# Experts' first product of a hybrid encoder, tiles 0 to 47 of each layer: high weights stream the high and low activations in one 512-column matmul

**Profiler page.** The page is one execution under the profiler, slowest core; times in us unless marked ns, Lnnn a source line. Parts: engine busy times, 40 slices in busy tenths (PEclk is TensorE's granted clock), DMA queues, the critical chain, the costliest instruction groups (busy, mean ns, idle before and its releaser), DMA issues.

```text
span 2123.3 us, 45776 instructions
## 1 busy us (share of the span) xinstructions
PE 2081.3 (98%) x14192; PEld 1905.9 (90%) x14192; DVE 1508.9 (71%) x3391; ACT 1295.1 (61%) x2621; POOL 1033.7 (49%) x831
## 2 busy tenths in 40 slices
PE   7999899999999999999999999999999999999998
PEld 6989789999999988888899888999999998888886
DVE  5776449947888577777767672599388885777776
ACT  7765565577777544444477775656777774444444
POOL 6751578887777400000067448788877772000000
PEclk9999999999999999999999999999999999999999
DMA  5520245554444565555634225455544445555654
GB/s 171 167 71 10 100 159 180 177 179 163 155 156 153 191 195 193 193 192 193 194 134 162 87 90 188 158 179 178 179 156 152 157 158 193 194 195 190 194 192 148
DMA packets 94160, 343.65 MB, mean 162 GB/s; under 512 B 10720, under 2 KB 10784, under 8 KB 93696
## 3 DMA queue, kind: packets, MB, share of 16 engines
q1 hardware_dynamic: 92880, 338.21, 48.0%
q0 software_dynamic: 912, 4.07, 0.6%
q10 hardware_dynamic: 288, 0.34, 0.1%
HBM read 341.53 MB, written 1.05 MB: 161 GB/s over the span
## 4 chain that ended last, share of the span: by engine, by line
PE 83%; POOL 8%; issue 5%; ACT 2%; DVE 1%; DMA 1%; POOLq 0%; DVEq 0%; ACTq 0%
PE bank L375 81%; POOL w_lo L1978 8%; ACT w_hi L1570 1%; DMA small<-in_ssd_d 0%; PE bank L555 0%; ACT arena L1570 0%; DVE arena L1134 0%; PE bank L477 0%; ACT arena L1597 0%; PE bank L767 0%; POOL small L1971 0%; PE bank L637 0%; DMA ring<-in_norm_final 0%; PE bank L409 0%; ACT arena L1800 0%
## 5 line engine op out<-in xcount | busy, mean ns | idle before, releaser
L1978 POOL TENSOR_TENSOR w_lo<-ring,w_hi 128x512 fp32r<-128x512 f32 x744 | 948.1, 1299 | 615.7 <-ACT w_hi L1570 606.6
L1570 ACT ACTIVATE w_hi<-ring 128x512 fp32r<-128x512 f32 x1280 | 800.3, 629 | 514.5 <-PE bank L375 504.6
L375 PE MATMUL bank<-hT,w_hi 128*128 128x256 f32 (+1 forms) x5152 | 980.8, 290 | 6.1 <-POOL w_lo L1978 3.8
L375 PEld LDWEIGHTS bank<-hT,w_hi 128*128 128x128 f32 x5152 | 809.2, 191 | 20.9 <-POOL w_lo L1978 5.0
L375 PE MATMUL bank<-hT,w_lo 128*128 128x256 f32 x2688 | 758.8, 283 | 0.0
L1036 DVE TENSOR_TENSOR w_lo<-ring,w_hi 128x512 fp32r<-128x512 f32 x536 | 378.0, 705 | 197.1 <-ACT w_hi L1570 191.3
L375 PEld LDWEIGHTS bank<-hT,w_lo 128*128 128x128 f32 x2688 | 514.4, 191 | 0.0
L375 PE MATMUL bank<-w_hi,p_ag_hi 128*128 128x512 f32 x1024 | 398.4, 389 | 0.0
L375 PE MATMUL bank<-w_lo,p_ag_hi 128*128 128x512 f32 x1024 | 398.4, 389 | 0.0
L375 PE MATMUL bank<-w_hi,p_ag_lo 128*128 128x512 f32 x1024 | 398.3, 389 | 0.0
L375 PEld LDWEIGHTS bank<-w_lo,p_ag_hi 128*128 128x128 f32 x1024 | 192.2, 188 | 40.0
(11 more groups left out here) (261 smaller groups left out, 1861.9 us busy)
## 6 DMA issues: line engine op xcount, KB each, us to landing
ring<-in_peer_u SPq DMA_DIRECT2D x256, 512.0 KB, 3.5
ring<-in_peer_v SPq DMA_DIRECT2D x256, 512.0 KB, 4.3
ring<-in_peer_wq SPq DMA_DIRECT2D x32, 512.0 KB, 3.5
ring<-in_gdn_qkv SPq DMA_DIRECT2D x24, 512.0 KB, 3.5
ring<-in_ssd_xbc SPq DMA_DIRECT2D x24, 512.0 KB, 3.5
ring<-in_ssd_z SPq DMA_DIRECT2D x16, 512.0 KB, 3.5
ring<-in_ssd_out SPq DMA_DIRECT2D x16, 512.0 KB, 3.5
ring<-in_gdn_z SPq DMA_DIRECT2D x8, 512.0 KB, 3.5
```

The costliest lines, as they stand in the source:

```text
L375: return pe.matmul(o, w, r, start=first, stop=last)
L1570: return act.activation(o, i, ACT.Copy, scale=scale)
L1978: pool.tensor_tensor(w_part[1][:, s, :], ring[:, n % RING, hf * 512:(hf + 1) * 512], w_part[0][:, s, :].bitcast(F32), ALU.subtract).then_i ...
```

**Old kernel.**

| | us |
|---|---|
| median of three runs | 2124.67 (2124.58 to 2124.94) |
| the profiled execution | 2125.05 |
| its span in the profile | 2123.3 |
| PE busy | 2081.3 (98% of the span) |
| DVE busy | 1508.9 (71%) |
| ACT busy | 1295.1 (61%) |
| POOL busy | 1033.7 (49%) |

**Task.**

```python
def _peer(h, w_q, sub_keys, u_tab, v_tab):
    q = (ht @ w_q).reshape(n_tok, PEER_HEADS, 2, PEER_HALF)
    s = jnp.einsum('thpd,hpkd->thpk', q, sub_keys)
    s_top, i_top = lax.top_k(s, PEER_TOPK)
    cand = (s_top[:, :, 0, :, None] + s_top[:, :, 1, None, :]).reshape(...)
    cand_id = (i_top[:, :, 0, :, None] * PEER_NKEYS + i_top[:, :, 1, None, :]).reshape(...)
    best, pos = lax.top_k(cand, PEER_TOPK)
    expert = jnp.take_along_axis(cand_id, pos, axis=-1)
    gate = jax.nn.softmax(best, axis=-1)
    ...
    act = jax.nn.gelu(jnp.einsum('thkd,td->thk', u_tab[eb], xb), approximate=False) * gb
    return jnp.einsum('thk,thkd->td', act, v_tab[eb])
```

**Change tried.** For tiles 0 to 47 (`WIDE` = 48) PE calls `wide_columns`, which was `wide_query` and serves the queries already. For each block one matmul of 512 columns has the high weights and both parts of the activations, so that columns 0 to 255 of the bank receive high by high and columns 256 to 511 high by low; one matmul of 256 columns adds low by high to the first half. The two halves of the bank are then added: ACT copies the second half to SBUF (`p_T`, which is free at that time), DVE adds it to the first half in PSUM (`sum_tile`), and ACT takes the GELU, two tiles later than the copy. Wide tiles go round banks 0 to 3, and the pairs of `in_pairs` use banks 4, 5 and 7 in place of 2 to 5, in groups of 3, 3 and 2 pairs in place of 4 and 4. The 48 `sum_tile` of a layer stand at fixed places in DVE's program: `spend` counts down by a number of nanoseconds given beside each group of operations and places one for every 2300. The exponential comes after tile 39, the turn after tile 51. Some semaphores of the two layers are shared now, with counts of 1 and 2.

```diff
-EXP_AT, TURN_AT = 36, 48
+WIDE, EXP_AT, TURN_AT = 48, 40, 52
+TOPK_PER_TILE, TOPK_AHEAD = 2300, 8300
...
+            def wide_hidden(lyr, i, n, it=0):
+                if i >= 4:
+                    pe.wait_ge(SEM["p_gelu"], it * 4 + (P * lyr + i - 3))
+                wide_columns(i % 4, n, it, 8)
...
                 for i in range(4):
+                    wide_hidden(lyr, i, n0 + i)
+                with pe.Fori(0, WIDE // 4 - 1) as it:
+                    for i in range(4, 8):
+                        wide_hidden(lyr, i, n0 + i, it)
+                for i in range(WIDE, TURN_AT):
                     hidden(lyr, i, n0 + i)
...
-            def top16(rows4):
+            def top16(rows4, spend, ns):
                 link(all_four(lambda v, top, idx: dve.max(top[:, 0:8], v)))
+                spend(ns)
                 all_four(lambda v, top, idx: dve.max_index(idx[:, 0:8], top[:, 0:8], v))
+                spend(ns + 330)
...
+                def sum_tile(i):
+                    dve.wait_ge(SEM["p_low"], WIDE * lyr + i + 1)
+                    v = PS[i % 4][:, 0:T]
+                    dve.tensor_tensor(v, v, p_T[:, i % 4, :], ALU.add).then_inc(SEM["p_sum"], 1)
+
+                def spend(ns):
+                    ahead[0] -= ns
+                    while ahead[0] <= 0 and summed[0] < WIDE:
+                        sum_tile(summed[0])
+                        summed[0] += 1
+                        ahead[0] += TOPK_PER_TILE
...
+                    spend(690 * len(heads))
...
+                def wide_gelu(i, it=0):
+                    act.wait_ge(SEM["p_sum"], it * 4 + (WIDE * lyr + i + 1))
+                    act.activation(row_of(i, it), PS[i % 4][:, 0:T], ACT.Gelu).then_inc(SEM["p_gelu"], 1)
+
+                def wide(i, it=0):
+                    split_half(n0 + i + 2, 0, it, 8)
+                    act.wait_ge(half_used, it * 8 + 2 * (n0 + i + 1))
+                    copy(p_T[:, i % 4, :], PS[i % 4][:, T:2 * T]).then_inc(SEM["p_low"], 1)
+                    split_half(n0 + i + 2, 1, it, 8)
+                    if i >= 2:
+                        wide_gelu(i - 2, it)
```

More of the change, by code:

```diff
@@ L821, in first_queries, with wide_columns @@
                 by_low_raw(1, 1)
-            def wide_query(bank, n):
+            def wide_columns(bank, n, it=0, step=0):
                 for hf in range(2):
-                    s = half(n, hf)
+                    s = half(n, hf, it, step)
                     for kk in range(KD // 2):
@@ L886, in experts @@
                 last.then_inc(SEM["p_Tps"], 1)
-                with pe.Fori(0, (EARLY - TURN_AT) // 4) as it:
-                    for i in range(TURN_AT, TURN_AT + 4):
-                        hidden(lyr, i, n0 + i, it, 4)
+                for i in range(TURN_AT, EARLY):
+                    hidden(lyr, i, n0 + i)
                 def maps4(it, q, first):
@@ L1390, in route @@
                     dve.wait_ge(SEM["p_s"], 8 * lyr + g + 1)
-                    last = top16([(p_s[:, t, hp, :], p_top[:, t, hp, :], p_idx[:, t, hp, :])
-                                  for hp in range(first_head, first_head + 4)])
-                link(last)
+                    top16([(p_s[:, t, hp, :], p_top[:, t, hp, :], p_idx[:, t, hp, :])
+                           for hp in range(first_head, first_head + 4)], spend, 1120)
                 link(dve.tensor_copy(flat(p_idxf, "t h k"), flat(p_idx, "t h k")))
@@ L1403, in route @@
                                            first[:, hs].to_broadcast(grid), second[:, hs].to_broadcast(grid), ALU.add))
+                    spend(2700)
                 for r0 in range(0, NT * PH, 4):
-                    last = top16([(p_cand[:, r, :], p_best[:, r, :], p_pos[:, r, :]) for r in range(r0, r0 + 4)])
-                link(last)
+                    top16([(p_cand[:, r, :], p_best[:, r, :], p_pos[:, r, :]) for r in range(r0, r0 + 4)], spend, 1660)
                 dve.tensor_tensor(p_gate, p_best, p_best[:, :, 0:1].to_broadcast([P, NT * PH, TOPK]),
@@ L1412, in route @@
                 link(dve.tensor_copy(flat(p_abf, "e h k"), flat(p_ab, "e h k")))
+                spend(4200)
                 link(dve.tensor_copy(lane_in_bank, const[:, C_IOTA, 0:TOPK]))
@@ L1430, in route @@
                     names = idx[:, :, e, :].rearrange("p h (o k) -> p h o k", o=1)
-                    for h0 in (0, NT * PH // 2):
+                    for h0 in (range(0, 6, 2), range(6, 12, 2), range(12, 16, 2)):
                         in_pairs(h0, lambda h, hs: dve.tensor_tensor(pair_in_bank(h), place[:, hs].to_broadcast(full), lane.to_broadcast(full), ALU.is_equal))
@@ L1434, in route @@
                         in_pairs(h0, lambda h, hs: dve.tensor_reduce(p_key[:, e, hs], hot[:, hs], AX.X, ALU.add))
+                spend(TOPK_PER_TILE * WIDE)
                 dve.wait_ge(SEM["p_exd"], lyr + 1)
```

99 lines of the change are left out of this document (54 added, 45 removed).

**After the run.** The edit cost 1.3% of the run time.

The changed kernel takes 2152.32 us (median of four runs, 2152.03 to 2155.8), the kernel before 2124.62 in four runs beside it: a ratio of 1.0132, 95% interval 1.0120 to 1.0144. The profiled execution took 2152.38, with a span of 2150.6 against 2123.3. It is slower by 27.3 us of span, and by 27.7 on the medians; the forecast was 27.0.

The account below looks back on a forecast made before the run. PE was taken to bound the tiles, with DVE serial after tile 47: 11.2 us lost plus 2.3 for the clock is 13.5 a layer, 27.0 in both, so 2151.7 us on the median; range 2139 to 2163.

Parts of the forecast that it names:

- T: Time at which PE has started all of tile 47; forecast 2.6 us earlier than before in a layer.
- first stall: PE at the turn, after its four narrow tiles, waits for `p_key`: 4.7 us.
- second stall: PE ahead of tile 58, after ACT waits for `p_Tsb`: 9.1 us in a layer.
- the walk: DVE's serial path after tile 47: `p_key` at T + 16.2, `p_Tsb` T + 39.9, tile 58 T + 43.4; 11.2 us lost per layer.
- Part 1: PE's wide tiles 0 to 47: 0.353 us a block, saving 0.055 us a tile, 2.6 us in a layer.
- Part 2: ACT and POOL in wide tiles: ACT's idle 1.3 us covers the 0.38 us copy; small stall at the exponential cancels.
- Part 5: PE's throttled clock after the second stall: 2.3 us in a layer, half of 4.6.
- the 3.27 us ahead of the first memset: DVE idle time behind `p_key`, an unknown term: may go (-3.3) or come again ahead of the third memset (+3.3).
- A (hidden): Rival: work behind tile 47 is hidden if DVE's path shrinks by 15 us, leaving part 1's gain, 2119.5; chance 0.05.
- B: Rival, less slow: no clock price and no idle time before the memset, 2140.5; chance 0.10.
- C, uneven wide tiles: Rival, slower: PE-ACT-DVE chain makes wide tiles uneven, or ACT delays POOL; 0.1 us a tile, 2161; chance 0.10.
- D, no gain by the wide form: Rival: PE's wide tiles still take 2.88 us each, giving 2156.9; chance 0.10.

Follow-up runs that it names:

- second trace: The changed kernel run once more with the same code, for another trace: 2149.24 us in one run.
- 2800 in place of 2300: Changed kernel with one DVE sum for every 2800 counted nanoseconds of the search instead of 2300: 2126.23 us, ratio 1.0001 to the kernel before.
- The written-out loop: Changed kernel with ACT's eight tiles behind the exponential written out instead of looped, nothing else: 2149.55 us, ratio 1.0108 to the kernel before.
- the kernel with a busy PE: Changed kernel plus 20 idle 512-column matmuls ahead of the turn and 28 ahead of tile 58 in each layer: 2149.75 us, ratio 1.0113.
- the kernel with narrow matmuls: Changed kernel with the old three matmuls per block in tiles 0 to 47, ACT's copy and DVE's sum kept: 2159.12 us, ratio 1.0153.
- the two with the loop written out at 2800: Kernel at 2800 per sum with ACT's eight tiles written out: 2120.34 us; the same with 4096 fill columns moved behind sums 22 to 29: 2119.79 us.
- the one without sums: Changed kernel without DVE's 48 sums in a layer, ACT's GELU taking the first half alone: 2120.58 us, ratio 0.9976.

**Why the forecast held, step by step.**

The forecast of 2151.7 and the measured 2152.3 agree better than the steps do, and better than two executions of the changed kernel: its second trace has a span 3.1 us shorter and loses 11.8 and 11.2 us in the layers. That the sum came within 1 us is luck; that the loss is that large and lies behind tile 47 is not. Per layer, from the changed kernel's first trace:

| step | forecast | measured |
|---|---|---|
| 1. wide block | 0.353 us | 0.347 or 0.353, by the execution |
| T against before | -2.6 | -1.9 / -1.6 |
| 4. 48th sum | T + 1.5 | T + 1.7 |
| `p_key` | T + 16.2 | T + 16.7 |
| first stall | 4.7 | 5.1 |
| tile 52 | T + 17.0 | T + 18.5 |
| `p_Tsb` | T + 39.9 | T + 39.4 |
| ACT's wait | 10 | 6.5 |
| second stall | 9.1 | 5.0 / 6.1 |
| tile 58 | T + 43.4 | T + 42.8 |
| 5. clock behind it | 2.3 | 1.6 / 2.1 |
| sum | 13.5 | 13.0 / 13.7 |

**Right: the bound, and the walk.** That DVE would be paced by PE and serial behind tile 47 is shown by its 33 waits of 42 tiles, and by 2800 in place of 2300, which alone takes the loss away. The lengths of the path came from rows of before, and in five traces with DVE's work in the order of the change, both layers of each, T to tile 58 is 42.6 to 42.9 us, whatever happened to clock, pace and tile form. What PE does meanwhile does not enter it.

**Right in sum, wrong in parts: T.** Part 1 took the saving from the query stretch as 0.055 us a tile. In these tiles it is that or twice that, 2.6 or 5.1 us in a layer; the query stretch had happened to run at the slow one of the two paces. The Trainium skill (TensorE: Matmul & The Clock Gate, Back-to-back issue gap) has 2.5 ns above the columns for a warm matmul taken by itself; by the traces one matmul and one weight load fewer save 6.7 or 13.3 ns a block. Part 2 let the exponential's stall cancel. It did not: 1.96 and 1.86 for 0.79 us, and in layer 0 a granted clock of 0.50 behind it. PE of the changed kernel there:

```profile
431.00:432.00 1.00, 1.00 (x5) 0.70 0.24 16
432.00:433.00 1.00, 1.00 (x5) 0.50 0.64 135
433.00:434.00 1.00, 1.00 (x5) 0.50 0.91 373
434.00:435.00 1.00, 1.00 (x5) 0.59 0.00 0
```

Layer 0: 5.1 gained in 48 tiles at the fast pace, less 1.2 and 1.7 for stall and clock and 0.3 for the late block at the fifth tile, leaves 1.9, and 1.9 was measured. Two mis-sized terms, of opposite signs. The written-out loop shows the second: without the middle load T was 3.5 us earlier in layer 0, where the slow clock went too, and 1.8 in layer 1.

**Wrong without consequence: the stalls.** The second stall of layer 0 was 4 us shorter than forecast because tiles 52 to 57 came late, by 0.5 with `p_key`, 0.9 at the turn and some 2 us by the clock behind the first stall, and the path was 0.6 shorter. I had written that the first stall's clock falls inside the second and costs nothing; it does, and so it must be taken off the second stall, which I forgot. The time is set by where tile 58 starts, not by how long PE stood ahead of it.

**The clock.** Part 5 took 2.3, and 1.6 and 2.1 came. Its reading of the earlier trace rows was a little long: 0.79 from 233 to 234 puts the end of the slow clock near 233.4, not 233.8, and half of that stretch is 2.1. That this price is paid behind tile 58 and not behind the turn is shown by the kernel with a busy PE.

**Inside the path.** `p_key` to `p_Tsb` took 22.7 us, where I had 23.7. The forecast let the 3.27 us ahead of the first memset go or come a second time. It could do neither: such idle time stands ahead of every memset and grows with its length, 0.11 us ahead of the third (768 columns) and 3.27 ahead of the first, in every trace that has it. The third memset follows with those 0.11, and the CAST of line 1450, 1.32 us before, takes 0.29 as line 1481.

**The rivals.** A (hidden) had the right condition: to make it hold, the 21 pair operations had to leave the path, and then the time was 2120 to 2126, where it had 2119.5. The path that A rests on is 38.4 us by the walk's own T + 1.5 and T + 39.9, not 39.2; 37.7 was measured. B fell by the two rows with 3.27 and 0.50. C, uneven wide tiles, is excluded by a pace that holds to 0.1% over 90 us; its other half, ACT delaying POOL, came true at one place, the stall at the exponential, where PE waits for POOL and 1.2 us more are lost. D, no gain by the wide form, is excluded by the pace of the blocks and by the kernel with narrow matmuls.

**What to carry to other kernels.**

Work that is tied to another engine's progress takes that engine's pace; count what stands behind the last tie, since that becomes serial, and set the distance of the ties from measured durations, not from the numbers that the program carries. Here 2300 counted nanoseconds were about 2.0 us; 2800 are, on the same scale, 2.4, and with the sum of 0.43 a tile's 2.8. When a stall is forecast, compute the moment at which the engine goes on, and leave the length of the stall to follow from it. A function table load in front of a loop body can cost more than the function: look for loads around single calls.

**What the runs showed of the hardware.**

- The same loop of 512- and 256-column matmuls runs at 0.3467 or 0.3533 us a block, by execution and stretch, with nothing between; blocks of three 256-column matmuls at 0.360 only.
- PE's stalls of 1.75 to 1.96 us at the exponential were followed by a granted clock of 0.50 in 6 of 16 layers (one of them layer 0 of the changed kernel) and not in the others (both layers of its second trace and of the kernel with 2800). The stalls of 3.2 at tile 58 and of 4.9 to 6.2 us at the turn and at tile 58 had it each time, those of 1.24 and 1.29 never.
- The float16 to float32 CAST of 128 x 256 (line 1450 before, 1481 in the changed kernel) took 1.27 to 1.39 us in the five kernels where a split of POOL had started before it (the kernel before, 2800 per tile, the two with the loop written out at 2800, and the one without sums), and 0.29 in all others, the changed kernel among them, where POOL stood idle from 484.1 to 491.1. The Trainium skill (SBUF — State Buffer, Who interferes with whom) says that a cast in a two-port mode and GpSimd shut each other out for a whole instruction. The traces agree: a split takes 1.30 us. No run here tried it apart.
- DVE's memset of 15,392 float32 columns took 12.88 us, with 3.27 us of idle time ahead of it that no other engine explains, in all ten traces that have it. That idle time was 1.45 us for 7200 columns, 0.59 for 3104, 0.42 for 2272 and 0.11 for 768: with it, each of the five took 1.04 to 1.05 ns a column. Reckon a memset by both, and not by its recorded duration alone, which gives 0.84.
